# Attention's preparation laid beside the input projection in a two-layer hybrid block

## What was changed

The preparation is cut into small operations that stand among the projection's jobs. `latent_op` is one third of a tile's latent preparation (transposes, query matmul, key and value matmul), two of them beside each scan step, through one PSUM bank; ScalarE empties it. Sums, roots and scalings of the latent heads are laid among the scan steps on VectorE (`latent_heads`), in two halves. Keys and latent queries are transposed beside the last jobs (`KT_JOB`), and gains that used to be VectorE or GpSimd multiplications are applied by ScalarE as it copies from PSUM (`scale=ncol(...)`). Differential queries are rotated, neighbourhood queries scaled, and both transposed, among the first latent units of attention (`query_late`, `Q_JOB`). GpSimd's normalisation of the neighbourhood heads goes over to VectorE.

```diff
+        Q_AT = 3 * NT
+        MOPS = 3 * NT
+        M_RED = {2: 0, 3: 1, 5: 2, 6: 3, 8: 4, 9: 5}
+        M_SQRT_AT = {SCAN_AT + 6: 0, SCAN_AT + 10: 1}
+        def m_ops(k):
+            return [2 * (k - SCAN_AT), 2 * (k - SCAN_AT) + 1] if SCAN_AT <= k < SCAN_AT + MOPS // 2 else []
+        Q_JOB = [{2: [0, 1], 3: [2, 3], 4: [4, 5]}, {2: [2, 3], 3: [4, 5]}]
...
+        KT_JOB = [{24 + q: [2 * q, 2 * q + 1] for q in range(6)}, {23 + q: [2 * q, 2 * q + 1] for q in range(5)}]
+        KT_JOB[0].update({30 + q: [KTN[0][2] + q] for q in range(NT)})
+        KT_JOB[1].update({28 + q: [KTN[1][2] + 3 * q + x for x in range(3)] for q in range(2)})
+        NDK_SQ, NDK_SQRT, NDQ_SQ, NDQ_SQRT = [22, 22], [25, 25], [29, 27], [35, 29]
...
@@ TensorE, in_proj, after a job's matmuls
+                        for o in m_ops(k)[0:1]:
+                            latent_op(L, o)
                         if SCAN_AT <= k <= SCAN_AT + 2 * NT:
                             scan_step(L, k - SCAN_AT)
+                        for o in m_ops(k)[1:2]:
+                            latent_op(L, o)
+                        for n in KT_JOB[L].get(k, []):
+                            key_transposes(L, n)
...
+            def latent_op(L, o):
+                t, part = o // 3, o % 3
...
+                if MOPS * L + o:
+                    pe.wait_ge(S("lat_ev"), MOPS * L + o)
+                if part == 0:
+                    for c in range(3):
+                        last = pe.transpose(PS[:, 7, c * P:(c + 1) * P], p[:, t, PM + c * P:PM + (c + 1) * P], ident)
+                elif part == 1:
...
+                    for c in range(2):
+                        last = pe.matmul(PS[:, 7, 0:384], cT(t)[:, c], wqb[:, c * 384:(c + 1) * 384], start=(c == 0), stop=(c == 1))
+                else:
+                    last = pe.matmul(PS[:, 7, :], cT(t)[:, 2], wkvb, start=True, stop=True)
+                last.then_inc(S("lat_ps"), 1)
...
@@ TensorE, attention, unit i
+                    for t in Q_JOB[L].get(i, []):
+                        pe.wait_ge(S("nq_norm"), L + 1)
+                        b = slot(Q_SLOT[L, t])
+                        for q, a in enumerate((GQ_NA, GQ_NA + P, GQ_DIF, GQ_DIF + P)):
+                            last = pe.transpose(PS[:, b, q * P:(q + 1) * P], gq[:, t, a:a + P], ident)
+                        last.then_inc(S("at_ps"), 1)
...
@@ TensorE, order of a layer
                 in_proj(L)
-                mla_prep(L)
-                key_transposes(L)
                 attention(L)
...
@@ ScalarE, in_proj, job k
+                    if k == Q_AT:
+                        seg_exp(L, Q_AT - SCAN_AT)
+                        act.wait_ge(S("st_ps"), 2 * NT * (L + 1))
...
+                    for o in m_ops(k)[0:1]:
+                        latent_evac(L, o)
+                    if SCAN_AT <= k < SCAN_AT + 2 * NT and k != Q_AT:
+                        seg_exp(L, k - SCAN_AT)
+                    for o in m_ops(k)[1:2]:
+                        latent_evac(L, o)
...
+                    for n in KT_JOB[L].get(k, []):
+                        key_evac(L, n)
+                    stats(L, k)
...
+            def stats(L, k):
...
+                if k == NDK_SQ[L]:
+                    act.wait_ge(S("m_norm"), L + 1)
+                    act.wait_ge(S("pj_ev"), PJ0[L] + Q_AT)
...
+                if k == NDQ_SQRT[L]:
+                    act.wait_ge(S("var_s"), 3 * L + 3)
+                    act.activation(ss3[:, t0:, 12:24], ss3[:, t0:, 12:24], ACT.Sqrt).then_inc(S("sqrt_s"), 1)
...
@@ VectorE, attention, unit i
+            def query_late(L, i):
                 t0 = out_tiles(L)[0]
...
+                if i == 0:
+                    link(rotate(heads(gq[:, CT:, GQ_DIF:GQ_DIF + 256], 8), A_B + 3 * N, 8))
+                if i == 1:
+                    vn = heads(gq[:, t0:, GQ_NA:GQ_NA + 256], 4)
+                    dve.tensor_tensor(vn, vn, over(ss3[:, t0:, 12:16], HD), mul).then_inc(S("nq_norm"), 1)
...
@@ VectorE, order of a layer
                 scan(L)
-                stats(L)
-                mla_prep(L)
+                nd_norm(L, 0)
+                nd_norm(L, 1)
                 attention(L)
```

## The program it belongs to

```python
# each layer: norm, ONE input projection, four head groups, output projection, mixture of experts
p_lat = split(a_lat @ w_in)          # 512 latent tokens; 256 context tokens likewise
# neighbourhood attention: q, k = rmsnorm(q, g_q), rmsnorm(k, g_k); near keys and all context keys
# latent attention (mla):
cq, ckv, kr = split(p, [256, 384])
q  = (rmsnorm(cq, g_qa) @ w_qb).reshape(b, n, 4, 96)
kv = (rmsnorm(ckv, g_kva) @ w_kvb).reshape(b, n, 4, 64 + 64)
k  = concat([k_nope, broadcast(kr)])
q, k = rmsnorm(q, g_q), rmsnorm(k, g_k)          # then rotation of the last 32 columns, latent tokens
# differential attention: q, k = rmsnorm(8 heads of 32), rotation of latent tokens
#   p = softmax(s1) - lam * softmax(s2)
# bidirectional scan (ssd): conv, chunked scan, y * silu(z), rmsnorm
```

## Baseline

| | us |
|---|---|
| median of 3 runs | 2190.45 (2185.1 to 2193.89) |
| the profiled execution | 2188.34, span 2186.5 |
| TensorE matmul busy | 1855.6 (85%) |
| VectorE busy | 826.2 (38%) |
| ScalarE busy | 546.8 (25%) |
| GpSimd busy | 119.7 (5%) |
| share of the chain that ended last | PE 69%, DVE 15%, DMA 6%, ACT 5% |

### One profiled run, no edit

How to read it: one execution, slowest core, us unless ns; L and a number is a source line. 1 busy time by engine, 2 the same in 40 slices (tenths; PEclk the granted TensorE clock), 3 DMA queues, 4 the chain that set the end, 5 groups by cost and what they waited for, 6 DMA issues and landing times.

```text
span 2186.5 us, 35854 instructions
## 1 busy us (share of the span) xinstructions
PE 1855.6 (85%) x15501; PEld 1131.0 (52%) x15501; DVE 826.2 (38%) x1665; ACT 546.8 (25%) x1137; POOL 119.7 (5%) x82
## 2 busy tenths in 40 slices
PE   5999998589889849999995699997599884999873
PEld 3555677356555335555552354575366533555432
DVE  3333545678921331111104442356778224111003
ACT  2212112457610411111110323112467221111100
POOL 0000003100010000000001000002100000000001
PEclk9999999799999959999997799998799996999986
DMA  9621011910150847789996121110000246999963
GB/s 367 216 89 39 30 31 63 290 42 1 60 198 13 294 175 272 280 296 337 389 337 241 31 71 39 30 50 30 0 1 1 78 154 216 341 386 384 386 226 125
DMA packets 198557, 361.34 MB, mean 165 GB/s; under 512 B 12184, under 2 KB 74144, under 8 KB 198144
## 3 DMA queue, kind: packets, MB, share of 16 engines
q1 hardware_dynamic: 175664, 316.29, 40.4%
q0 software_dynamic: 6736, 23.99, 3.4%
q10 hardware_dynamic: 16000, 18.75, 2.4%
HBM read 318.24 MB, written 40.77 MB: 164 GB/s over the span
## 4 chain that ended last, share of the span: by engine, by line
PE 69%; DVE 15%; DMA 6%; ACT 5%; SPq 3%; issue 2%; ACTq 0%; POOL 0%; DVEq 0%; POOLq 0%
PE ps L1202 13%; PE ps L870 13%; PE ps L1225 7%; PE ps L1125 6%; PE ps L855 6%; PE ps L968 4%; PE ps L1002 3%; PE ps L1027 2%; PE ps L839 2%; PE ps L819 2%; SPq L745 2%; PE ps L1262 1%; ACT arena L1491 1%; PE ps L1183 1%; DMA arena<-in_moe_w_up 1%
## 5 line engine op out<-in xcount | busy, mean ns | idle before, releaser
L1202 PE MATMUL ps<-arena 128*32 128x256 f32 x6080 | 355.0, 387 | 13.5 <-DMA arena<-in_moe_w_up 12.1
L870 PE MATMUL ps<-arena 128*128 128x256 f32 (+2 forms) x1056 | 352.5, 493 | 12.9 <-ACT arena L1393 11.9
L1202 PEld LDWEIGHTS ps<-arena 128*32 128x32 f32 x6080 | 203.4, 112 | 148.2 <-issue 22.5
L870 PEld LDWEIGHTS ps<-arena 128*128 128x128 f32 x1056 | 202.9, 195 | 142.1 <-issue 114.2
L2222 DVE TENSOR_TENSOR arena<-ps,arena 128x128 f32<-128x128 f32 x95 | 27.7, 291 | 498.0 <-ACT arena L1587 498.0
L1225 PE MATMUL ps<-arena 128*32 128x256 f32 x3040 | 183.3, 382 | 2.0 <-DVE arena L2228 1.8
L1125 PE MATMUL ps<-arena 128*128 128x512 f32 (+1 forms) x384 | 138.8, 522 | 2.0 <-DVE arena L1946 2.0
L855 PE MATMUL ps<-arena 128*128 128x256 f32 (+1 forms) x384 | 130.1, 498 | 11.8 <-ACT arena L1371 11.6
L968 PE MATMUL ps<-arena 32*128 32x256 f32 (+5 forms) x528 | 125.4, 496 | 6.1 <-ACT arena L1491 2.8
L1491 ACT ACTIVATE arena<-ps,att_small 128x768 f32<-128x768 f32 (+2 forms) x160 | 123.1, 772 | 16.3 <-DVE att_small L1865 14.2
L1225 PEld LDWEIGHTS ps<-arena 128*32 128x32 f32 x3040 | 89.8, 109 | 62.8 <-DVE arena L2228 2.1
(11 more groups left out here) (335 smaller groups left out, 2074.0 us busy)
## 6 DMA issues: line engine op xcount, KB each, us to landing
arena<-in_moe_w_gate SPq DMA_DIRECT2D x32, 2048.0 KB, 14.8
arena<-in_moe_w_up SPq DMA_DIRECT2D x32, 2048.0 KB, 21.3
arena<-in_moe_w_down SPq DMA_DIRECT2D x32, 2048.0 KB, 14.0
arena<-in_w_mod SPq DMA_DIRECT2D x24, 2048.0 KB, 17.3
y_rows<-zeros_t SPq DMA_DIRECT2D x2, 9216.0 KB, 51.9
arena<-in_w_in SPq DMA_DIRECT2D x6, 2048.0 KB, 7.9
arena<-in_w_in SPq DMA_DIRECT2D x8, 1024.0 KB, 5.7
y_rows<-arena ACTq DMA_DIRECT2D x76, 96.0 KB, 6.9
```

What stands on the lines that cost most here:

```text
L870: last = pe.matmul(PS[:, 4 + k % 2, 0:ch[2]], aT[:, c, t * P:(t + 1) * P], wbuf[:, j % 2, c, 0:ch[2]], start=(c == 0), stop=(c == DC - 1))
L1202: last = pe.matmul(PS[32 * q:32 * q + 32, 2 + g % 2, 0:2 * P], xT(k % 2)[:, a:a + SUB], gate_up_cols(r, c, q), start=(c == 0), stop=(c == ...
```

## A guess before measuring

Projection was taken as bound by TensorE, preparation as a chain through ScalarE, VectorE and latent matmuls that left TensorE partly idle. Gain (32.6 + 4 - 13) + (38 + 4 - 13) = 53 us gave 2137 us, range 2112 to 2162 us.

## On the chip

New time over old: 0.9712, so faster.

| | before | after |
|---|---|---|
| median, us | 2192.17 (4 runs, 2185.1 to 2194.61) | 2127.73 (4 runs, 2123.32 to 2132.56) |
| span of the profiled execution, us | 2186.5 | 2128.4 |
| TensorE busy, us | 1855.6 (85%) | 1843.5 (87%) |
| VectorE busy, us | 826.2 | 797.0 |
| ScalarE busy, us | 546.8 | 574.8 |

The ratio is 0.9712, with a 95% interval of 0.9678 to 0.9745: 64.4 us less between the medians. The forecast was 2137 us, within 2112 to 2162 us.

What follows compares the result with a forecast made beforehand.

Steps and rivals of the forecast that it cites:

- The main cause, overlap: Preparation in both layers: VectorE's chain runs behind projection jobs, TensorE's work stays and its idle time goes.
- The idle term: Preparation before the first attention score: TensorE's idle time goes, 32.6 us in the first layer, about 38 in the second.
- The clock term: Preparation of each layer: a steadier granted clock gives back some 4 us per layer.
- the tail: Start of attention: late query root, scalings and rotation add time, charged at 13 us per layer.
- the late root: Behind the last projection job: query root taken there, so reciprocal and two scalings precede the first maximum, about 6 us.
- two scalings: Behind the query root, ahead of the first maximum: two scalings of 1.8 and 1.7 us at best.
- the rotation: Among the first latent units: a rotation and a scaling of some 6 us, stretched while GpSimd works on scan output.
- The way to a slower kernel: Projection loop: in-order ScalarE adds 3.5 us waiting in each of 12 scan steps, both layers, 84 us; about 2221 us.

## Looking back

### Why the forecast of 2137 us was right, and which terms were off

The forecast was 53 us of gain, from three terms: TensorE's idle time in the old preparation goes (32.6 and 38 us), a steadier clock gives back 4 us per layer, and a new tail at attention's start takes 13 us per layer. Measured, the median went from 2192.17 to 2127.73 us, 64.4 us.

**The main cause, overlap, was right.** The preparation had left TensorE waiting while VectorE and ScalarE scaled, rotated and took roots; it now runs behind projection jobs. With the same new operations put back behind the projection, in the old place, the kernel took 2192.81 us, 1.0004 (0.9986 to 1.0023) of the time before: the lighter operations and GpSimd's release gave nothing by themselves. Against that run the kernel after is 34.9 and 29.8 us shorter from the first projection job to the first score, and TensorE's idle time there falls from 30.2 to 5.0 and from 27.6 to 7.8 us. Whether the old operations would have gained as much in the new place was not run.

**The idle term was a little too large.** It was read as the length of the old gap less its busy time, 91.2 - 58.6 us in the first layer, and the loop was taken to add no waits. Over projection and preparation, idle time fell by 30.5 and 33.8 us, 64.3 in all where 70.6 had been charged; 5.0 and 7.8 us remain.

**The clock term was too small, and a second saving was missing.** 4 us per layer had been set down for the clock, without a row that carried it. TensorE's busy time in projection and preparation fell by 28.5 us over both layers, where these 8 had been counted. With the place of the operations alone changed and TensorE's instructions the same, it fell by 9.7 us in the first layer (256.05 to 246.33) and 10.0 us in the second (224.86 to 214.86), the mean granted clock rising from 0.95 and 0.94 to 0.99. About 16 of these 19.7 us are the clock, by an estimate that sets each group that ran at a lower clock against the same group at 1.00: eight key transposes took 1.98 us at 0.50, behind a wait of 7.05 us, and 1.09 us at 1.00. The rest is that small groups standing alone between waits cost more: the same eight took 0.87 us at 1.00 among projection jobs. The other 8.8 of the 28.5 us hold the queries' transposes, which left this stretch for attention and which the forecast had not credited. So of the 64.7 us that the new place gave, about 45 are idle time, about 16 clock and some 3 standing alone.

The old gap of 91.2 us in the first layer had a mean clock of 0.81. TensorE's two levels are 1.2 and 2.4 GHz, so such a mean is 38% of the gap, or 35 us, at the lower one (an estimate). A sum that books all of TensorE's busy time as staying misses what this costs. The Trainium skill says in "TensorE: Matmul & The Clock Gate", Part 1, that the throttled state is the default and activity releases it. The traces agree in part: the clock was 0.67 from 400.3 to 427.8 us of the kernel before, with TensorE busy for 8.4 of 27.5 us, but in the kernel that let GpSimd's passes over the scan's output wait it was 0.63 over 60 us of attention in which TensorE was busy for 58.2, and no run here shows why.

**The total was nearer than its terms.** Idle time gave 6.3 us less than counted and the tail cost 3.1 us more, while busy time gave 20.5 us more: 11 us more gain in all. That these errors partly cancel is luck.

**The tail was about right in size, and half seen.** Attention grew by 14.1 and 15.0 us, where 13 each had been charged. That it is the price of the query work moved there, and not of the overlap, is shown by the run with the preparation put back behind the projection: it keeps the query work in attention, and its attention is 13.2 and 12.4 us longer than the kernel before's. The terms named were the late root, two scalings (1.77 us each, as forecast) and the rotation, stretched by GpSimd. What was missed are two tiny operations for lambda, a product and a difference, that stand ahead of the first maximum: 3.34 and 2.24 us in the first layer beside GpSimd, 0.22 and 0.16 us when GpSimd's passes were made to wait for four units of attention. That brought the first maximum 5.2 us nearer to the first score, but in the second layer attention went only from 165.7 to 165.1 us, and the whole kernel's median was 2132.77 us. So the stretching is shown as a fact, and as a price of the whole kernel it is not.

**The way to a slower kernel did not come.** The fear was that ScalarE, which takes its instructions in order, would hold up the projection's jobs by 3.5 us in each scan step. In the first layer TensorE waited 0.5 us in all for a projection bank, where it had waited 6.9 us before, and the longest wait of the whole loop is 2.1 us, which stood there before as well. TensorE's waits for ScalarE's copies, one line of the kernel before and one of the kernel after (total, times, longest):

```profile
PE ps L870 <- ACT arena L1393: 6.9, 1, 6.9
...
PE ps L913 <- ACT arena L1460: 0.5, 1, 0.5
```

**Spreading the queries is worth less than the overlap.** With all query work put at the first unit, TensorE waited 17.6 us in one piece in the first layer, yet attention lost only 6.9 and 2.3 us in the profiles. TensorE's idle time there rose by only 8.7 and 5.6 us, so the units that follow wait less.

### What to carry to other kernels

Where a serial stage leaves the bounding engine idle, its gain by overlap is the idle time plus what the lower clock and the breaks took from the busy time around it, here about 45 us and 20 us; read the granted clock of the stage and price both. Work that is cheaper but still serial can move its price to the next stage: here operations that shortened the preparation by 28.1 us over both layers lengthened attention by 25.6 us, and the kernel stood at 2192.81 us. Look at what stands first in an in-order stream behind a moved stage: here an operation of 64 columns sat on the critical chain for 3.3 us.

### What the runs showed of the hardware

A VectorE product of two SBUF operands of 64 columns took 3.32 us beside the first of GpSimd's three passes over 1,536 columns, and 0.22 us without it; it ended 0.1 us behind the pass. The reduction of one operand behind it took 0.22 us in both kernels, in the one during GpSimd's second pass. Order matters: a VectorE scaling of 1,536 columns with two SBUF operands, begun 0.2 us before the first pass, took 1.76 us as it did without GpSimd, and the pass 4.85 us where it took 3.45 us when it was made to wait for four units of attention. The Trainium skill says in "SBUF — State Buffer", "Who interferes with whom", that a VectorE instruction with two SBUF inputs contends with a GpSimd instruction that reads SBUF, and that a reduction on trn2 never contends; in "Summary: rules for kernel authors" it says that the second one to issue fully blocks until the first finishes. These durations and ends agree.
